# A two-layer encoder trunk on eight cores: order of the fetches at three places, and attention units of one whole bank

**Profile.** One profiled execution on the slowest core, in us unless ns is written; L12 is line 12 of the kernel. 1 busy time (PEld: TensorE's weight loads), 2 busy tenths in 40 slices (PEclk: granted clock), 3 DMA queues, 4 the chain that ended last, 5 costly groups with the idle time before them and its releaser, 6 DMA issues.

```text
span 2044.9 us, 30743 instructions; the slowest of 8 cores (2034.3 to 2044.9 us)
## 1 busy us (share of the span) xinstructions
PE 1778.9 (87%) x10556; PEld 839.1 (41%) x10556; DVE 871.9 (43%) x1588; ACT 815.2 (40%) x1514; POOL 450.7 (22%) x588
## 2 busy tenths in 40 slices
PE   2587698778999999999978768778899999999996
PEld 1233344353444444444434334435444444444442
DVE  1335799447542111322143678843765221123113
ACT  2445787447321111311145588844753111131111
POOL 1011488420000000000022369964000000000000
PEclk9789899899999999999989989979899999999998
DMA  8223011171223356343544201114420543456443
GB/s 195 74 59 59 1 22 22 31 164 24 83 42 69 69 107 137 69 76 69 128 88 100 45 1 22 22 30 114 74 83 1 84 81 59 82 114 128 70 71 96
DMA packets 52663, 146.51 MB, mean 72 GB/s; under 512 B 5024, under 2 KB 15520, under 8 KB 50464
## 3 DMA queue, kind: packets, MB, share of 16 engines
q0 software_dynamic: 26000, 89.29, 25.6%
q1 hardware_dynamic: 26512, 55.26, 9.0%
HBM read 214.91 MB, written 18.91 MB: 114 GB/s over the span
## 4 chain that ended last, share of the span: by engine, by line
PE 70%; DVE 9%; issue 8%; ACT 7%; POOL 4%; DMA 2%; DVEq 0%; ACTq 0%; SPq 0%; POOLq 0%
PE ps L690 39%; PE ps L1135 15%; PE ps L1081 5%; ACT SCR L1156 5%; PE ps L724 3%; DVE hT L1515 2%; ACT mixT L1156 2%; PE ps L1019 2%; PE ps L1057 2%; POOL SCR L494 1%; DVE SCR L1512 1%; PE ps L1059 1%; DMA lbc<-lbraw 1%; DVE SCR L1515 1%; DVE mixT L1515 1%
## 5 line engine op out<-in xcount | busy, mean ns | idle before, releaser
L690 PE MATMUL ps<-hT,WB 128*128 128x512 bf16 x4352 | 989.1, 386 | 65.1 <-DVE hT L1515 22.6
L690 PEld LDWEIGHTS ps<-hT,WB 128*128 128x128 bf16 x4352 | 423.1, 99 | 587.5 <-issue 116.0
L1156 ACT ACTIVATE SCR<-ps 128x512 f32<-128x512 f32 (+8 forms) x588 | 304.1, 533 | 624.4 <-PE ps L690 557.1
L1512 DVE TENSOR_TENSOR SCR<-SCR,ps 128x512 bf16<-128x512 f32 x176 | 121.1, 688 | 461.2 <-ACT SCR L1156 461.2
L1135 PE MATMUL ps<-SCR,WB 128*128 128x512 bf16 x1408 | 313.0, 379 | 0.0
L1156 ACT ACTIVATE SCR<-XT 128x512 bf16<-128x512 f32 x144 | 89.2, 628 | 357.2 <-DVE XT L1512 353.3
L1156 ACT ACTIVATE SCR<-SCR 128x512 f32<-128x512 f32 (+2 forms) x344 | 214.2, 643 | 31.7 <-POOL SCR L539 7.4
L1512 DVE TENSOR_TENSOR XT<-XT,ps 128x512 f32<-128x512 f32 x128 | 88.0, 688 | 316.6 <-PE ps L1135 268.1
L1135 PEld LDWEIGHTS ps<-SCR,WB 128*128 128x128 bf16 x1408 | 137.8, 98 | 166.1
L516 POOL DMA_DIRECT2D WB<-w_gu x44 | 31.5, 716 | 763.8 <-PE ps L690 672.6
L1081 PE MATMUL ps<-mixT,SCR 128*128 128x512 bf16 x512 | 120.3, 379 | 0.0
(11 more groups left out here) (115 smaller groups left out, 1616.4 us busy)
## 6 DMA issues: line engine op xcount, KB each, us to landing
WB<-w_gu POOLq DMA_DIRECT2D x44, 1024.0 KB, 8.6
WB<-w_dn POOLq DMA_DIRECT2D x32, 704.0 KB, 6.7
WB<-w_in POOLq DMA_DIRECT2D x14, 1024.0 KB, 8.9
mixT<-glu SPq DMA_DIRECT2D x32, 270.0 KB, 5.0
XT<-x SPq DMA_DIRECT2D x8, 1024.0 KB, 11.5
x_mid<-XT SPq DMA_DIRECT2D x32, 256.0 KB, 3.8
XT<-x_mid SPq DMA_DIRECT2D x8, 1024.0 KB, 9.8
out<-XT SPq DMA_DIRECT2D x32, 256.0 KB, 2.4
```

The source lines that it names most:

```text
L690: last = eng.matmul(bank[0:n, :], w[:, kc, c0:c0 + n], hT[:, kc, tb(blk)], start=kc == 0, stop=kc == KC - 1)
L1156: return eng.activation(out=out, in_=in_, func=func, **kw)
L1512: return eng.tensor_tensor(out=out, in0=a, in1=b, op=op)
```

**Timings so far.**

| | before |
|---|---|
| time, median of 3 | 2049.33 us |
| the profiled execution: time / span of its slowest core | 2046.46 us / 2044.9 us |
| busy PE / DVE / ACT / POOL | 1778.9 (87%) / 871.9 (43%) / 815.2 (40%) / 450.7 (22%) us |
| chain that ended last, by engine | PE 70%, DVE 9%, issue 8%, ACT 7%, POOL 4%, DMA 2% |
| mean granted clock of that core | 0.956 |
| values' projection and what ends before it, 419 to 449 us: PE busy, DMA share, GB/s | 21.92 us, 0.91, 215 |
| the same in the second layer, 1406 to 1436 us | 22.29 us, 0.89, 218 |

**Task.**

```python
for l in range(2):                       # SEQ 2048, D_MODEL 1024, FFN 2816
    h = _rmsnorm(x, mix_norm_g[l])
    p = h @ w_in[l]
    hq, hff, hfb, hi, hg, nq, nk, nv, ca, cg = jnp.split(p, split_idx, axis=-1)
    y_hg = _hgrn2(hq, hff, hfb, hi, hg, lbs[l], hg_norm_g[l])      # 4 heads, both directions
    y_na = _neighbourhood_attention(nq, nk, nv, na_rpb[l])
    y_cv = _conformer_conv(ca, cg, conv_w[l], conv_b[l], conv_ln_g[l], conv_ln_b[l])
    mixed = jnp.concatenate([y_hg, y_na, y_cv], axis=-1)
    x = x + mixed @ w_out[l]
    h = _rmsnorm(x, ffn_norm_g[l])
    gt, up = jnp.split(h @ w_gate_up[l], 2, axis=-1)
    x = x + (jax.nn.silu(gt) * up) @ w_down[l]
return _rmsnorm(x, final_norm_g)

def _neighbourhood_attention(...):       # 32 rows of 64 tokens, 4 heads of 64
    # row r attends to the 8 rows from clip(r - 4, 0, 24), and there to 16 columns
    s = einsum(q, k) * 0.125 + bias      # outside the 16 columns: NEG_INF
    o = einsum(softmax(s), v)
```

**Change tried.**

- The bf16 constants (`kb`) are fetched ahead of the weights. The first weight piece is issued once the third quarter of input block 0 is in, block 1 once the first piece is in, and pieces two and three once half of block 1 is in too.
- Head 0's piece now stands ahead of the convolution's and the values' in each layer. The buffers are dealt out so that at the layers' border head 0 takes the one that the third last down-projection piece leaves, the convolution the second last's, the values the last's.
- The fetches of the output weights and of the residual's blocks 2 and 3 wait for the end of the values' projection.
- Attention's units are of 512 columns each: a whole row of keys, or two partly seen rows (`kr` and `kr - 8`) side by side in one bank. The table addition and the exponential take the whole bank, the matmuls still go by rows of keys. A pair of heads has 8 units for each group, 32 in all, with the same number of matmuls.

```diff
@@ -146,11 +146,18 @@
 
         pieces = []
         for l in range(DEPTH):
-            pieces += [("conv", l), ("v", l)] + [("h", l, h) for h in range(4)] + [("qk", l), ("nv", l)]
+            pieces += [("h", l, 0), ("conv", l), ("v", l)] + [("h", l, h) for h in range(1, 4)] + [("qk", l), ("nv", l)]
             for half in range(2):
                 pieces += [("gu", l, half, s) for s in range(NJ // 2)] + [("dn", l, half, fc) for fc in range(KC)]
-        slot_of = {name: i % 3 for i, name in enumerate(pieces)}
-        before = {pieces[i]: pieces[i - 3] for i in range(3, len(pieces))}
+        slot_of, before, held = {}, {}, {}
+        per_layer = len(pieces) // DEPTH
+        for i, name in enumerate(pieces):
+            j = i % per_layer
+            turn = [0, 1, 2, 1, 2, 0, 1, 2][j] if j < 8 else j - 8
+            slot_of[name] = (i // per_layer * 2 + turn) % 3
+            if slot_of[name] in held:
+                before[name] = held[slot_of[name]]
+            held[slot_of[name]] = name
         weights = [sig("weights_in_slot%d" % i) for i in range(3)]
         w_out_in = [sig("w_out_in_%d" % i) for i in range(2)]
 
@@ -302,16 +309,30 @@
         def kr0(r):
             return min(max(r - 4, 0), 24)
 
-        def ki_units(g):
+        def key_units(g):
+
+
             r0 = 8 * g
-            found = []
+            rows = {}
             for kr in range(kr0(r0), kr0(r0 + 7) + 8):
-                rows = [r for r in range(r0, r0 + 8) if kr0(r) <= kr <= kr0(r) + 7]
-                found.append((kr, rows[0], rows[-1]))
-            return found
-
-        NA_UNITS = [(g, ki, kr, ra, rb, ki == len(ki_units(g)) - 1) for g in range(4)
-                    for ki, (kr, ra, rb) in enumerate(ki_units(g))]
+                seen = [r for r in range(r0, r0 + 8) if kr0(r) <= kr <= kr0(r) + 7]
+                rows[kr] = (kr, seen[0], seen[-1])
+            whole = [[v] for v in rows.values() if v[2] - v[1] == 7]
+            late = sorted(v for v in rows.values() if v[1] > r0)
+            packed = [[v, rows[v[0] - 8]] for v in late]
+            return whole + packed
+
+        NA_UNITS = []
+        for g in range(4):
+            for ki, parts in enumerate(key_units(g)):
+                first = parts[0][1] - parts[0][0] + 7
+                placed, at = [], 0
+                for kr, ra, rb in parts:
+                    assert ra - kr + 7 == first + at
+                    placed.append((kr, (ra - 8 * g) * 64, at * 64, (rb - ra + 1) * 64))
+                    at += rb - ra + 1
+                assert at == 8
+                NA_UNITS.append((g, ki, first, placed, ki == 7))
 
         def gu_order(half):
             if half:
@@ -418,6 +439,7 @@
                 eng.dma_start(out=xst[0][:, 2 * k:2 * k + 2, :], in_=x_d[0, :, 2 * k:2 * k + 2, :]).then_inc(*x_in[0][k].by(0, 16))
             eng.dma_start(out=scm[:], in_=scm_d).then_inc(*consts.by("scm", 16))
             eng.dma_start(out=lbc[:, 0:16], in_=lbraw_d).then_inc(*consts.by("all", 16))
+            sp.wait_ge(weights[slot_of[pieces[0]]], pieces[0])
             for b in range(1, 4):
                 if b >= 2:
                     sp.wait_ge(x_h, (b - 2, KC - 1))
@@ -463,6 +485,7 @@
                     if b >= 2:
                         sp.wait_ge(h_pe, (l, "o", 15))
                         sp.wait_ge(h_pool, (l, "qinB", 15))
+                        sp.wait_ge(a_pe, (l, "nv", 7))
                     else:
                         sp.wait_ge(a_pe, (l, 1, "s", len(NA_UNITS) - 1))
                         sp.wait_ge(a_dve, (l, 1, "s", len(NA_UNITS) - 1))
@@ -626,10 +649,13 @@
                 middle(l, "B", i - 2)
 
             eng.memset(zpad, 0.0).then_inc(*misc.by("zpad"))
+            eng.dma_start(out=kb[:], in_=kb_d).then_inc(*kb_in.by("in", 16))
+            pool.wait_ge(x_in[0][2], 0)
             for n in range(3):
                 fetch(pieces[n])
-                if n == 0:
-                    eng.dma_start(out=kb[:], in_=kb_d).then_inc(*kb_in.by("in", 16))
+                if n == 1:
+                    pool.wait_ge(weights[slot_of[pieces[0]]], pieces[0])
+                    pool.wait_ge(x_in[1][1], 1)
             n = 3
             for l in range(DEPTH):
                 if l:
@@ -671,10 +697,11 @@
                 pool.wait_ge(a_pool, (l, "V"))
                 pool.wait_ge(h_pe, (l, "o", 15))
                 pool.wait_ge(h_dve, (l, "mix", 15))
+                pool.wait_ge(a_pe, (l, "nv", 7))
                 for i in range(2):
                     eng.dma_start(out=WO[i], in_=w_out_d[l, i], max_dma_last_dim=8192).then_inc(*w_out_in[i].by(l, 16))
                 n = pieces.index(("nv", l)) + 1
-                end = pieces.index(("h", l + 1, 0)) + 1 if l + 1 < DEPTH else len(pieces)
+                end = pieces.index(("v", l + 1)) + 1 if l + 1 < DEPTH else len(pieces)
                 for name in pieces[n:end]:
                     fetch(name)
 
@@ -1028,23 +1055,22 @@
                 total = len(NA_UNITS)
                 for pr in range(2):
                     def scores(u):
-                        g, ki, kr, ra, rb, last = NA_UNITS[u]
-                        n = (rb - ra + 1) * 64
+                        g, ki, first, placed, end = NA_UNITS[u]
                         if u >= 4:
                             pe.wait_ge(a_act, (l, pr, "p", u - 4))
                         elif pr:
                             pe.wait_ge(a_act, (l, 0, "p", total - 1))
-                        eng.matmul(PS[u % 4][:, 0:n], Kbd[:, pr, kr, :], QN[:, pr, ra * 64:ra * 64 + n], start=True,
-                                   stop=True).then_inc(*a_pe.by((l, pr, "s", u)))
+                        for kr, c0, at, n in placed:
+                            last = eng.matmul(PS[u % 4][:, at:at + n], Kbd[:, pr, kr, :],
+                                              QN[:, pr, g * 512 + c0:g * 512 + c0 + n], start=True, stop=True)
+                        last.then_inc(*a_pe.by((l, pr, "s", u)))
 
                     for u in range(3):
                         scores(u)
                     for u in range(total):
                         if u + 3 < total:
                             scores(u + 3)
-                        g, ki, kr, ra, rb, end = NA_UNITS[u]
-                        n = (rb - ra + 1) * 64
-                        c0 = (ra - 8 * g) * 64
+                        g, ki, first, placed, end = NA_UNITS[u]
                         Ob, Db = PS[4 + (g % 2) * 2], PS[5 + (g % 2) * 2]
                         if ki == 0:
                             if g >= 2:
@@ -1054,10 +1080,15 @@
                                 pe.wait_ge(a_act, (l, 0, "ln", g + 2))
                                 pe.wait_ge(a_dve, (l, 0, "mix", g + 2))
                         pe.wait_ge(a_act, (l, pr, "p", u))
-                        eng.matmul(Ob[:, c0:c0 + n], Vbd[:, pr, kr, :], PT[u % 4][:, 0:n], start=ki == 0, stop=end,
-                                   skip_group_check=True)
-                        eng.matmul(Db[:, c0:c0 + n], obd, PT[u % 4][:, 0:n], start=ki == 0, stop=end,
-                                   skip_group_check=True).then_inc(*a_pe.by((l, pr, "o", u)))
+                        for i, (kr, c0, at, n) in enumerate(placed):
+                            stop = end and i == len(placed) - 1
+                            eng.matmul(Ob[:, c0:c0 + n], Vbd[:, pr, kr, :], PT[u % 4][:, at:at + n], start=ki == 0,
+                                       stop=stop, skip_group_check=True)
+                        for i, (kr, c0, at, n) in enumerate(placed):
+                            stop = end and i == len(placed) - 1
+                            last = eng.matmul(Db[:, c0:c0 + n], obd, PT[u % 4][:, at:at + n], start=ki == 0,
+                                              stop=stop, skip_group_check=True)
+                        last.then_inc(*a_pe.by((l, pr, "o", u)))
 
             def out_proj(l):
                 def square_sum(n):
@@ -1426,15 +1457,14 @@
                         act.wait_ge(a_act, (l, pr, "ln", g))
                         fn(rec, rec, AF.Exp, scale=-1.0).then_inc(*a_act.by((l, pr, "rec", g)))
 
-                    for u, (g, ki, kr, ra, rb, end) in enumerate(NA_UNITS):
-                        n = (rb - ra + 1) * 64
+                    for u, (g, ki, first, placed, end) in enumerate(NA_UNITS):
                         act.wait_ge(a_dve, (l, pr, "s", u))
                         if u >= 4:
                             act.wait_ge(a_pe, (l, pr, "o", u - 4))
                         elif pr:
                             act.wait_ge(a_pe, (l, 0, "o", total - 4 + u))
-                        fn(PT[u % 4][:, 0:n], PS[u % 4][:, 0:n], AF.Exp).then_inc(*a_act.by((l, pr, "p", u)))
-                        if g and ki == 3:
+                        fn(PT[u % 4], PS[u % 4][:], AF.Exp).then_inc(*a_act.by((l, pr, "p", u)))
+                        if g and ki == 2:
                             act.wait_ge(a_pe, (l, pr, "o", u - ki - 1))
```

(10 more changed lines are left out.)

**Predicted.** The prediction took TensorE's waits at four places on the chain that ended last as what the change shortens, its work staying the same: 9 + 10 + 12 + 4 = 35 us off 2049.3, so 2014 us, between 2003 and 2027.

**Outcome.** The edit saved 2.2% of the run time.

The changed kernel takes 2004.24 us, the median of 4 runs (2003.56 to 2006.60), against 2049.31 us before: ratio 0.9782, 95% interval 0.9765 to 0.9799, so 45 us less. That is 10 us more than forecast, near the lower end of the range.

The account below looks back on a forecast made before the run.

Parts of the forecast that it names:

- Values' projection: TensorE's stops of 2.64 and 3.06 us there vanish once the fetches move behind it; 5 us a layer, gain 10 us.
- That the late thing is the instructions: In the values' projection, TensorE's stops with nothing awaited but its own issue were read as instructions coming late; 2.64 and 3.06 us.
- Start: Before the first activation, its small constant lands near 15.5 us instead of 26.5, behind about 2.6 MB; gain 9 us.
- the convolution's weights now come last, near 37 us, and may be 2 us late: At the kernel's start, the convolution's weights lie about 6.5 MB deep in the fetches, so may delay it 2 us.
- Attention: A layer's attention stage takes 57 us instead of 63.1, through 64 hand-overs instead of 106; gain 12 us over two layers.
- Border: Between layers, VectorE's last norms and scan limit the gain from earlier head 0 weights to about 4 of 9.8 us.
- The strongest way to a slower end: Stops belong to dense matmuls; postponed 6 MB slow attention and output projection 15 us a layer; about 2060 us; slower: 0.03.

**Why the prediction was right in direction and short by a fifth.**

The main cause of the 45 us is the order of the fetches. In the traces, the means over eight cores, 15.5 us come from the two projections of attention's values, which the residual's and the output weights' transfers no longer disturb, 13.0 from the start, 10.5 from attention's longer units and 3.5 from the layers' border (from the last down-projection of the first layer to the second layer's first matmul of the recurrence's values). With 0.7 given back elsewhere that is 41.8; the kernel before was 2.9 us quicker in its profiled execution than in its median. The forecast was 35 us: 10, 9, 12 and 4.

- **Values' projection: forecast 10 us, measured 15.5; the term that was mis-sized most.** The mechanism was right. TensorE stopped inside a run of small matmuls with nothing awaited, and the prediction read this as instructions coming late beside heavy transfers. With both fetches put back beside the projection it took 25.4 and 24.2 us again instead of 16.5; with the residual's 4 MB alone, on SyncE's queue, 21.1 and 20.3 us; with the output and feed-forward weights alone, on GpSimd's queue, 21.2 and 20.4 us. So it is the traffic and not a queue, and the dense matmuls alone don't stop: at a DMA share of 0.02 all 512 ran without one. The Trainium skill, Trainium Kernel Development and Optimization, section Key Constraints, says that transfers of all the issuing queues run on the same 16 DMA engines and interleave. The trace agrees: in the first layer's projection before the change SyncE's queue has 50.0% and GpSimd's 51.3% of the 16 engines' time. What the size missed: the prediction added two stops of the chain, 2.64 and 3.06 us. There was a third of 1.41 us, and behind the first stop the granted clock was 0.68, so that 127 matmuls took 5.36 us instead of 3.7. These four add up to the 8.8 us between 25.21 and 16.45 us.
- **That the late thing is the instructions** was a reading of the chain in the prediction, and the traces bear it out. Each of the 143 stops of over 0.5 us in these projections, on all cores, ends 0.8 to 1.6 us after a packet of the DMA queue "q8 instruction". Before the change none of these packets starts in the 11 us ahead of the first stop; after it they start 3.3 to 4.2 us apart and TensorE doesn't stop. A packet takes about as long beside the traffic (0.96 to 1.12 us in the projection before) as without it (0.90 to 1.13 us after): it starts late, and why the traffic makes it start late isn't shown. In the first layer the stops stand at the same matmuls in each kernel that has them, 127 and 126 apart, and each matmul has its weight load, so some 254 instructions. The queue moved 1.44 MB in 88 packets over the kernel, 16.4 KB each. The Trainium skill, Perfetto Trace Analysis, section The 4-stage abstract model, gives an instruction 64 bytes; by that figure 254 of them are an estimated 16.3 KB, one packet, and the row agrees.
- **Start: forecast 9 us, measured 13.0.** The step "the convolution's weights now come last, near 37 us, and may be 2 us late" failed: it misread the diff, as does the description of the change, which has pieces two and three wait together. The wait for half of block 1 stands behind the second fetch, so the convolution's piece leaves together with head 0's at 12.34 us, and only the values' piece waits. TensorE's first 48 matmuls ran without a stop. The constant landed at 13.97 us where 15.5 was estimated. With the old order alone put back, the first projection came 13.4 us later and the last down-projection ended 13.5 us later, on another chip; against a kernel with the new order on that same chip it is 12.6 us at the first projection and 11.6 us at the first layer's values' projection. So about 1 us of it was hidden, if any. What the pacing did cost, ScalarE's wait of 4.13 us for GpSimd's work behind the waiting fetch, was almost covered by the norm of block 1: the first projection gained 12.9 us, block 1's projection 12.4 and the values' projection of the first layer 13.0.
- **Attention: forecast 12 us, measured 10.5, partly by luck.** The prediction said that VectorE's busy time stays about 50 us and that fewer hand-overs save the time. The first half failed. The prediction set 64 additions at their single duration against a busy time before in which neighbours overlap: the 106 additions before last 484 ns on the mean, 51.3 us added up, and were busy for 47.0. Measured, the additions' busy time fell from 47.0 to 41.3 us, and the idle time of VectorE's groups only from 11.8 to 10.0, so the waits on VectorE's side gave 1.8 us at most. By the forms before, an addition of 64 columns took 232 ns and one of 512 took 693 ns, so 66 ns for 64 columns more and 166 ns that each pays whatever its width. 42 fewer in a layer are 7.0 us by these durations, of which 5.7 show as busy time. ScalarE's exponentials took 224 and 595 ns at these widths, 171 ns whatever the width, and their busy time fell by 5.2 us, so whose fixed part set the stage's pace stays open. That the units are the cause is shown: with the old ones alone put back the stage took 62.5 and 62.3 us instead of 56.7 and 57.5, and VectorE was busy for 51.35 us, with the 6 MB arriving beside it. The stage's forecast of 57 us held; the 12 us came from the slowest core's 63.1 us before, and on the mean of the cores it was 62.1 and 62.6.
- **Border: forecast 4 us, measured 3.5.** VectorE's norms hold the scan, and the gain stops there, as forecast: TensorE begins 2.4 us ahead of these norms instead of 6.1 us behind their start, and then waits 5.88 us for VectorE. Holding back head 0's piece alone could not be made a clean test, since the pieces behind it in the same queue came late too; that kernel's border took 37.5 us. So the 3.5 us rest on the two traces alone.
- **The strongest way to a slower end** did not happen: the postponed 6 MB cost attention next to nothing (56.5 and 57.0 us with them out of its way, 56.7 and 57.5 with them in it), and from the first layer's output projection to its last down-projection it is 527.65 us in all runs.
- The cores' spread counts as well, since the slowest core sets the time: 10.6 us before and 6.1 us after. It isn't explained by the stops alone: with both fetches beside the projection it was 12.8 us, with the residual alone there 7.5, and with head 0's piece held back, a kernel almost without stops, 16.8.

**What to carry to other kernels.**

Where a dense stretch of short matmuls shows idle time that ends in "issue", look at the DMA share there and at when the packets of the instruction queue come, and move what isn't needed soon behind it; count all stops, and the matmuls at a lower granted clock behind them. At the start, fetch in the order of first use, small constants ahead of large pieces; but a queue that waits also holds all that stands behind it. Where VectorE or ScalarE works on pieces of uneven width, fit a line through their durations and price a packing by the fixed part of each instruction saved; here that gave 7.0 us a layer, and 5.1 to 5.4 came.

**What was not expected of the hardware.**

- A stop of 4.13 us was followed by a granted clock of 0.50 over the next 84 matmuls (4.69 us instead of 2.54), while after other stops (1.41 and 3.06 us before the change) the clock stayed at 1.00 and after one of 2.64 us it was 0.68. A stop's price varies by more than its length.
- Either of two transfers, 4 MB on one queue from the projection's beginning or the weights on the other from its middle, cost about as much (21.1 and 21.2 us), and both together 25.4: the costs nearly add. With the 4 MB alone two of the three stops, 0.86 and 0.60 us, stand where the core's DMA engines are idle.
- The same 6 MB cost next to nothing beside some 318 matmuls in 57 us of attention, and half of the stage again beside 512 matmuls in 16 us. How fast the instructions are used up would explain this; no run varies it.
